# A decoder layer's input projection: the weights streamed in three passes instead of four, with six tiles projected ahead of the expert gathers

### What is the reference?

```python
# mixer: one projection, D_MODEL 1024 -> IN_WIDTH 3400
qa, ka, va, qi, ki, wi, qr, kr, vr, gr = split_cols(rms_norm(x, norm_attn_w) @ w_in)   # + rope
att = sparse attention: top 256 keys per query by an indexer's scores
o_r = chunkwise retention (a state carried from tile to tile)
h   = x + concat(att, retention_out(o_r, gr)) @ w_out
# PEER: 8 heads x 16 experts for each token, out of 16384
q = rms_norm(h) @ peer_w_q ; top-k of product keys -> eid, gate
hval = einsum('thkd,td->thk', u_emb[eid], x);  coef = gate * gelu(hval)
y = rms_norm(h + einsum('thk,thkd->td', coef, v_emb[eid]))
```

### Which lines change?

The second pass takes tiles 2 to 5 instead of 2 and 3, and the third pass (tiles 4 and 5) is gone: three passes in place of four. The two x buffers now serve three tiles each; the x rows and rope tables of tiles 4 and 5 are loaded with the early ones. The due times of the fronts of tiles 4, 5 and 6 are moved up by up to 50 us in the scheduler's time.

```diff
-PASSES = [(0, 1), (2, 3), (4, 5), (6, 7, 8)]
+PASSES = [(0, 1), (2, 3, 4, 5), (6, 7, 8)]
 PASS = {t: p for p, tiles in enumerate(PASSES) for t in tiles}
 EARLY = 2
 EARLY_TILES = [t for tiles in PASSES[:EARLY] for t in tiles]
...
-FRONT_DUE = [(-1200.0, -800.0), (-400.0, 0.0), (-150.0, 400.0), (400.0, 750.0), (700.0, 1200.0), (1200.0, 1550.0),
-             (1500.0, 2000.0), (2000.0, 2350.0), (2350.0, 2870.0)]
+FRONT_DUE = [(-1200.0, -800.0), (-400.0, 0.0), (-150.0, 400.0), (400.0, 750.0), (750.0, 1150.0), (1150.0, 1500.0),
+             (1450.0, 2000.0), (2000.0, 2350.0), (2350.0, 2870.0)]
...
         xT = [weights[:, 22528 + 1024 * t:22528 + 1024 * (t + 1)].rearrange(chunked, k=KC) for t in EARLY_TILES]
         rot = [weights[:, 29952 + 144 * t:29952 + 144 * (t + 1)] for t in EARLY_TILES]
-        xa += xa
+        xa = xa * 3
...
-            sp.dma_start(weights[:, 29952:30528].rearrange("p (t n) -> p t n", t=4),
-                         c_rope[0:4 * P, :].rearrange("(t p) n -> p t n", p=P)).then_inc(rot_in, 16)
+            sp.dma_start(weights[:, 29952:29952 + 144 * len(EARLY_TILES)].rearrange("p (t n) -> p t n", t=len(EARLY_TILES)),
+                         c_rope[0:len(EARLY_TILES) * P, :].rearrange("(t p) n -> p t n", p=P)).then_inc(rot_in, 16)
...
-                elif what == "scale" and PASS[t] == 0:
-                    filled(sp, ("xT", t, 1))
-                    sp.wait_ge(x_scaled, t + 1)
-                    load_x(t + 2)
+                elif what == "scale" and PASS[t] < EARLY:
+                    if t + 2 in EARLY_TILES:
+                        filled(sp, ("xT", t, 1))
+                        sp.wait_ge(x_scaled, t + 1)
+                        load_x(t + 2)
```

### What did one profiled run look like?

One profiled execution on the slowest core, in us unless ns is written; L12 is line 12 of the kernel. 1 busy time (PEld: TensorE's weight loads), 2 busy tenths in 40 slices (PEclk: granted clock), 3 DMA queues, 4 the chain that ended last, 5 costly groups with the idle time before them and its releaser, 6 DMA issues.

```text
span 3521.9 us, 36322 instructions
## 1 busy us (share of the span) xinstructions
PE 2567.4 (73%) x11039; PEld 1250.4 (36%) x11039; DVE 2286.3 (65%) x6398; ACT 1451.4 (41%) x4069; POOL 1213.9 (34%) x1084
## 2 busy tenths in 40 slices
PE   8994766675787865885799965785786765665757
PEld 7872322231344521341355621441432312222312
DVE  4337788668755588578856687568964468443655
ACT  2222445343622245645622346646622583332222
POOL 0002344344433334233423334334433433343443
PEclk9997878987899977898899997898987877788879
DMA  5644999999999999989999999889899887998998
GB/s 186 229 142 203 394 408 420 412 403 410 415 421 410 405 376 422 379 351 421 356 382 405 395 374 420 320 331 421 349 409 373 335 327 287 367 385 366 362 421 334
DMA packets 207347, 1279.13 MB, mean 363 GB/s; under 512 B 26417, under 2 KB 42449, under 8 KB 65425
## 3 DMA queue, kind: packets, MB, share of 16 engines
q0 software_dynamic: 155520, 1128.34, 78.8%
q1 hardware_dynamic: 51632, 148.47, 11.3%
HBM read 1251.14 MB, written 20.72 MB: 361 GB/s over the span
## 4 chain that ended last, share of the span: by engine, by line
DMA 32%; PE 31%; DVE 19%; ACT 8%; issue 5%; POOL 4%; SPq 0%; DVEq 0%; ACTq 0%; POOLq 0%
DMA weights<-in_uv,eid 28%; PE yacc L1216 11%; PE bank L1015 9%; DVE weights L1746 8%; POOL weights L2107 3%; PE bank L1176 3%; PE bank L1134 2%; ACT diag L2018 2%; ACT spare L2033 1%; ACT coef L2012 1%; PE bank L1071 1%; DVE weights L1679 1%; DVE weights L1402 1%; DVE weights L1675 1%; DMA out_ik_s<-spare 1%
## 5 line engine op out<-in xcount | busy, mean ns | idle before, releaser
L2107 POOL DMA_INDIRECT weights<-in_uv,eid x1056 | 1183.5, 1121 | 2129.7 <-PE yacc L1216 1632.8
L1746 DVE CUSTOM_DVE_ANT_0 weights<-weights,xp 128x1024 f32<-128x1024 f32 x1056 | 1272.6, 1223 | 791.2 <-DMA weights<-in_uv,eid 784.0
L1216 PE MATMUL yacc<-weights,diag 128*64 128x512 f32 (+1 forms) x4224 | 1270.6, 722 | 638.9 <-ACT diag L2018 638.6
L1216 PEld LDWEIGHTS yacc<-weights,diag 128*64 128x64 f32 (+1 forms) x4224 | 303.0, 155 | 1434.0 <-ACT diag L2018 928.2
L2008 ACT ACTIVATE gl<-hv 128x2 f32<-128x2 f32 x528 | 106.9, 202 | 1319.4 <-DVE hv L1746 1318.3
L2018 ACT ACTIVATE diag<-main,coef 128x64 f32<-128x64 f32 x1024 | 300.4, 340 | 31.9 <-PE yacc L1216 15.8
L2033 ACT ACTIVATE spare<-kv,cut 128x384 bf16<-128x384 f32 (+6 forms) x224 | 252.8, 1129 | 61.8 <-DVE cut L1573 44.3
L2012 ACT ACTIVATE coef<-gl,gate 128x1 f32<-128x1 f32 x1056 | 253.4, 287 | 17.3
L1015 PE MATMUL bank<-weights 128*128 128x256 f32 (+1 forms) x896 | 195.1, 377 | 1.1 <-DVE xp L1661 1.0
L1015 PEld LDWEIGHTS bank<-weights 128*128 128x128 f32 x896 | 166.9, 194 | 23.6 <-issue 1.7
L1134 PE MATMUL bank<-weights 128*128 128x512 f32 (+1 forms) x288 | 141.7, 627 | 9.9 <-DMA weights<-in_w_out 9.9
(11 more groups left out here) (292 smaller groups left out, 2654.2 us busy)
## 6 DMA issues: line engine op xcount, KB each, us to landing
weights<-in_w_out SPq DMA_DIRECT2D x72, 512.0 KB, 11.1
weights<-in_w_in SPq DMA_DIRECT2D x26, 1024.0 KB, 5.0
weights<-in_uv,eid POOLq DMA_INDIRECT x1056, 12.1
Hb<-h_scratch SPq DMA_DIRECT2D x7, 1700.0 KB, 11.1
Hb<-in_w_in SPq DMA_DIRECT2D x22, 512.0 KB, 15.1
ahead<-in_w_in SPq DMA_DIRECT2D x20, 512.0 KB, 13.1
h_scratch<-spare SPq DMA_DIRECT2D x52, 128.0 KB, 11.1
mid<-in_w_in SPq DMA_DIRECT2D x10, 512.0 KB, 10.5
```

The source lines that it names most:

```text
L1216: mm = nc.tensor.matmul(yacc[p0:p0 + W, 512 * j:512 * (j + 1)], diag[:, n % 4, 0:W], ring[:, n % RING, D + 512 * j:D + 512 * (j + 1)], sta ...
L1746: ins = V.tensor_tensor_reduce(u, u, xp[:, t % 2, s % 2 if t < TILES else 0, :], 1.0, 0.0, ALU.mult, ALU.add, hv[:, n % RING:n % RING + 1])
L2107: pool.indirect_dma_start(dst, None, table, bass.IndirectOffsetOnAxis(ap=ids, axis=0)).then_inc(s, 16)
```

### How fast was the old version?

| | |
|---|---|
| median of 3 runs | 3518.82 us (3516.37 to 3525.71) |
| profiled execution: its time, its span | 3523.75 us, 3521.9 us |
| PE, DVE, ACT, POOL busy | 73%, 65%, 41%, 34% |
| DMA | 1279.13 MB, mean 363 GB/s |
| gathers (`weights<-in_uv,eid`) | x1056, 1128 MB on the pool's queue |
| chain that ended last | DMA 32%, PE 31%, DVE 19% |

### What happened to the run time?

The kernel now needs 1.3% more time.

The changed kernel takes 3566.26 us (median of 4 runs, 3565.32 to 3569.3) against 3521.09 us for the kernel before beside it: 45.2 us slower, a ratio of 1.013 with a 95% interval of 1.0112 to 1.0147.

A forecast was written before the change was run, and what follows sets the result against it. Until 309 us, work for the first gather bounds the kernel; then the gathers' DMA transfers set the pace. A start 75 us later less 50 us saved makes +25 us; predicted 3541 us, range 3500 to 3580 us.

The forecast's parts named there:

- its sum: Whole kernel: +75 us for the later start less 50 us for the missing gathers' time, +25 us.
- direction: Whole kernel: slower at 0.58, same at 0.18, faster at 0.24.
- mechanism: Work added ahead of the first gather delays it; a pass removed in 920 to 1320 us, where DMA was the limit, saves time.
- the start: First gather, at 309.5 us before: waits for the last projected piece too, 60 to 90 us later.
- the saving: 920 to 1320 us: without the removed pass, the missing 19 gathers at 2.67 us each make 50 us.
- The floor of 60 us: Least delay of the first gather: 102 us of added TensorE work less 43 us of gaps.
- the gaps would absorb pieces: 120 to 309 us: TensorE, busy 145.7 of 189 us, has 43 us of gaps to absorb some added work.
- Tile 1's work ahead of the pieces: Before the first gather: the second tile's output and query matmuls precede lowest-priority pieces; delay put at 60 to 90 us.
- The strongest way to the other side: Start moves only 40 us, chains running ahead in 2720 to 3320 us give 20 us; ends at 3490 us.

### Why the change made the kernel slower, and where the prediction was off

The main cause of the 45 us is that the first gather starts 161.1 us later, and 89.1 us of that come from the place of tile 1's steps in the static order and not from the added projection. With tile 1's attention alone held back until tiles 2 to 5 were projected, the first gather left at 381.5 us instead of 470.6 and the kernel took 3501.66 us instead of 3566.26: the same change, 0.7% faster than the kernel before in place of 1.3% slower.

The prediction was 3541 us, 25 us from a start 75 us later and a saving of 50 us (on the 3518.8 us of the kernel before, its sum makes 3544). Its direction and mechanism held: a late start against a pass less, with DMA pacing the gathers. The term that failed is the start, sized far too small; the saving was sized too small as well. These two errors offset each other in part, and that the sum missed by only 20 us is luck.

The table follows single gathers. "Later" tells by how many us the same gather starts after that of the kernel before, each kernel in its profiled execution (executions of one kernel differ by up to 13 us):

| gathers issued ahead of it | kernel before, us | changed kernel, later | changed kernel, tile 1 held back, later | kernel before, gathers held, later | kernel before, 10.74 MB not loaded, later |
|---|---|---|---|---|---|
| 0 | 309.5 | 161.1 | 72.0 | 86.1 | -0.7 |
| 50 | 451.7 | 142.5 | 72.2 | 65.8 | 0.3 |
| 200 | 855.2 | 138.3 | 66.9 | 61.9 | 0.2 |
| 350 | 1311.4 | 88.2 | 13.1 | 56.5 | -18.4 |
| 512 | 1798.0 | 50.5 | -18.6 | 53.2 | -23.1 |
| 768 | 2579.4 | 52.0 | -19.9 | 59.9 | -22.7 |
| 1055 | 3493.9 | 45.5 | -19.0 | 58.6 | -26.2 |

- **The start: forecast 60 to 90 us, measured 161.1.** The forecast took two more tiles' TensorE work (102 us) less the 43 us in which TensorE stood from 120 to 309 us, and up to 30 us more for tile 1's work going in ahead of the added pieces (a piece is one column block of one tile's projection). The floor of 60 us was near: with tile 1 held back the start moved 72.0 us, and TensorE was busy all 47 us from 262 to 309. The step that failed is that the gaps would absorb pieces in the changed kernel too: TensorE stood 189 - 137.0 = 52.0 us from 120 to 309 us there, no less than before. A gap in a trace belongs to whoever stands next in the engine's order, and there it was an attention step of tile 1, behind tile 0's choice of experts on VectorE: TensorE waited 43.7 us with 31 pieces, 111.8 us of work, queued behind that step. Tile 1's work ahead of the pieces was named and got too little: against the variant with tile 1 held back, TensorE stood 47.0 us longer and did 36.1 us more work that isn't projection, 83.1 of the 89.1 us. These two parts are read from the traces; no run has one without the other. The Trainium skill, page "PSUM — Partial Sum Buffer", section "Engine vs sequencer instructions", says that matmuls start and complete in program order; the trace agrees, with no piece run in those 43.7 us.
- **A late start is not lost in full.** The sum charged it whole. Holding the gathers of the kernel before until tile 1's expert queries were there, 86.1 us with no work added, cost 56.6 us at the end; the 89.1 us of tile 1's place cost 64.6 us. Most of the return comes early: over the first 200 gathers the kernel before with its gathers held wins back 24.2 us and the changed kernel 22.8, but the variant with tile 1 held back only 5.1. The first two have tile 1's attention, output and expert queries done before the first gather; the third has the output, the queries and most of the attention still to do. That points to this work, done ahead, as what is given back, and not to a fixed share of the delay; it was not tried apart.
- **The saving: forecast 50 us, some 88 us measured.** It was counted in the stretch where the removed pass lay, and there it held: between the 200th and the 350th gather (855 to 1311 us of the kernel before) the changed kernel wins back 50.1 us and the variant with tile 1 held back 53.8. What was missed is the stretch behind it, up to the 512th gather (1798 us), with 37.7 and 31.7 us more. Over both stretches these are 87.8 and 85.5 us, whatever the start; the kernel before with its gathers held wins back 8.7 there, so some 77 to 88 us belong to the missing pass. For the changed kernel the whole is 161.1 - 22.8 - 50.1 - 37.7 - 5.0 = 45.5 us.
- **What the saving is made of** is shown in part. The loads were priced well: leaving 10.74 MB of the pass unloaded gave 23.3 us, where 2.67 us for each gather of 1.05 MB makes 27. At that measured rate the 18.4 MB that leave the gathers' stretch (13.93 of weights, 3.5 of stored rows, 1.0 of x) are some 40 us, an estimate. The Trainium skill, page "DMA: Bandwidth & Descriptors", section "Issuing engines are not separate DMA queues", says that transfers started by different engines share the same 16 DMA engines; those 23.3 us, from loads that SyncE issues beside gathers of the pool, agree. The other 37 to 48 us were not tried apart: the pass's 103 us of TensorE are gone too, and the fronts no longer have that projection ahead of them. Over 1320 to 2120 us the DMA share is 1.00 instead of 0.96.
- **The moved due times** are not the cause: put back in the changed kernel they cost 13.6 us, put back in the variant with tile 1 held they gave 3 us.
- **The strongest way to the other side** was a start only 40 us late, with 20 us won back in the weak DMA stretch at 2720 to 3320 us. Neither came: the start was never near that, and from the 768th gather on (2579 us) the changed kernel wins back 6.5 us. The kernel gets faster with a start 72 us late, because the missing pass was worth more than 50 us.

### What carries over to other kernels?

Idle time of an engine that walks a fixed list can be filled only by what stands next in that list, so before gaps are taken off an added cost, look up which instruction ended each gap and whether the new work would stand ahead of it or behind. When work is moved in front of a long stream, give it precedence over whatever the stream does not yet need. Price the late start and the saving apart, each by a variant that has only the one, since a sum of two large terms hides errors in both. Then compare when the same item of the stream starts in each kernel: that shows in which stretch time is lost or won, which the end alone cannot.

### What was not expected?

Holding the stream of gathers back by 86.1 us cost 56.6 us and not all of it, although the DMA engines are at a share of 1.00 over long stretches. The return does not come from the weak DMA stretch (share 0.85 from 2720 to 3320 us in the kernel before): the delay falls to 65.8 us over the first 50 gathers, by 452 us of the kernel before, and from the 768th gather to the last only from 59.9 to 58.6. And TensorE's granted clock followed the gap: a mean of 0.62 of 2.4 GHz in the 47 us in which it stood at the attention step (its lower level, 0.50, from 275 us on), 1.00 in the same 47 us once pieces filled them.
